# Two items of the expert stage change places: the one-expert item ahead of the four-expert item

## What was changed

The third and the fourth item trade places in the two tables from which every engine builds its loop, so the order of products, gathers and transfers changes for them on all engines. The experts of each item, its seats, its buffers and its number of pieces (24 for the quad, 6 for the wide one) stay as they are.

```diff
-ITEM_KINDS = ("pair", "pair", "quad", "wide", "pair", "pair", "pair", "single")
+ITEM_KINDS = ("pair", "pair", "wide", "quad", "pair", "pair", "pair", "single")
 ITEMS = len(ITEM_KINDS)
 PAIRS = ITEMS - 1
 SORTED = 12
-ITEM_EXPERTS = ((12, 13), (14, 15), (8, 9, 10, 11), (0,), (1, 2), (3, 4), (5, 6), (7,))
+ITEM_EXPERTS = ((12, 13), (14, 15), (0,), (8, 9, 10, 11), (1, 2), (3, 4), (5, 6), (7,))
 FIXED_ITEMS = 2
 ITEM_IN = [4 * len(e) for e in ITEM_EXPERTS]
 ITEM_OUT = [2 * len(e) for e in ITEM_EXPERTS]
```

## The program it belongs to

```python
scores = softmax(h @ w_router)                       # 16 experts in 4 groups
gidx = argmax(sum of the 2 best of each group)       # top-1 group
eidx = top_k(scores inside that group, 2)            # top-2 experts
gate = weights of those two, summing to 1
a = einsum('bld,edf->blef', h, w1)                   # (1024 -> 512)
b = einsum('bld,edf->blef', h, w3)                   # (1024 -> 512)
act = silu(a) * b * gate[..., None]
moe = einsum('blef,efd->bld', act, w2)               # (512 -> 1024)
x = x + g2 * moe
```

## Baseline

| | us |
|---|---|
| median of 3 | 1184.91 |
| lowest, highest | 1184.12, 1187.78 |
| profiled execution: time | 1184.12 |
| profiled execution: span | 1182.3 |
| TensorE (PE) busy in the span | 1137.2 (96%) |
| VectorE (DVE) busy | 510.8 (43%) |
| ScalarE (ACT) busy | 215.3 (18%) |

### Its profile

How to read it: one execution, slowest core, us unless ns; L and a number is a source line. 1 busy time by engine, 2 the same in 40 slices (tenths; PEclk the granted TensorE clock), 3 DMA queues, 4 the chain that set the end, 5 groups by cost and what they waited for, 6 DMA issues and landing times.

```text
span 1182.3 us, 17513 instructions
## 1 busy us (share of the span) xinstructions
PE 1137.2 (96%) x6966; PEld 878.2 (74%) x6966; DVE 510.8 (43%) x1154; ACT 215.3 (18%) x452; POOL 41.2 (3%) x83
## 2 busy tenths in 40 slices
PE   6999999999999989999989999999999999999996
PEld 5688888878887757666458888887888875666653
DVE  2469867666637111111243886653153641111113
ACT  3341113231030101120124111323201210000011
POOL 1001200000000000000000111000000000000000
PEclk9999999999999989999999999999999999999998
DMA  9658946545698999999745687443338899999991
GB/s 382 269 214 308 326 158 240 206 151 220 248 421 356 413 420 420 421 420 420 319 199 196 214 289 262 173 166 114 135 143 347 357 389 420 422 421 420 422 416 54
DMA packets 55799, 351.51 MB, mean 297 GB/s; under 512 B 6960, under 2 KB 7136, under 8 KB 18336
## 3 DMA queue, kind: packets, MB, share of 16 engines
q1 hardware_dynamic: 51552, 337.75, 72.0%
q0 software_dynamic: 4160, 12.58, 3.0%
HBM read 346.08 MB, written 2.65 MB: 295 GB/s over the span
## 4 chain that ended last, share of the span: by engine, by line
PE 90%; DMA 6%; DVE 2%; ACT 1%; issue 1%; SPq 0%; DVEq 0%; ACTq 0%
PE bank L811 26%; PE bank L1107 15%; PE bank L1146 8%; PE bank L991 7%; PE bank L1087 5%; PE bank L1012 5%; PE bank L806 5%; PE bank L1187 4%; PE bank L822 3%; DMA ring<-in_weights 3%; DMA ring<-in_experts 2%; DMA lent<-in_experts 1%; PE bank L735 1%; PE bank L1122 1%; PE bank L1063 1%
## 5 line engine op out<-in xcount | busy, mean ns | idle before, releaser
L811 PE MATMUL bank<-h,ring 128*128 128x256 f32 x1472 | 324.8, 380 | 0.0
L811 PEld LDWEIGHTS bank<-h,ring 128*128 128x128 f32 x1472 | 277.4, 190 | 40.1 <-issue 3.2
L1775 DVE SCALAR_TENSOR_TENSOR ring<-ring 128x1024 f32<-128x1024 f32 x128 | 151.7, 1222 | 13.2 <-DMA ring<-in_mod_weights 4.9
L1107 PE MATMUL bank<-ring,gates 128*64 128x256 f32 (+2 forms) x1216 | 131.4, 388 | 2.3 <-ACT gates L1615 2.3
L1107 PEld LDWEIGHTS bank<-ring,gates 128*64 128x64 f32 (+2 forms) x1216 | 87.0, 135 | 37.7 <-ACT gates L1615 2.8
L1107 PE MATMUL bank<-lent,gates 128*64 128x256 f32 (+2 forms) x704 | 82.9, 393 | 10.4 <-DMA ring<-in_experts 8.6
L1107 PEld LDWEIGHTS bank<-lent,gates 128*64 128x64 f32 (+2 forms) x704 | 54.9, 138 | 36.3 <-issue 15.3
L1695 DVE SCALAR_TENSOR_TENSOR gates<-gates,bank 128x512 f32<-128x512 f32 (+1 forms) x16 | 10.5, 655 | 141.3 <-issue 134.4
L1087 PE MATMUL bank<-uc,gates 128*128 128x128 f32 x512 | 60.4, 276 | 0.1
L2267 DVE COPY uc<-bank 128x512 f32<-128x512 f32 x14 | 9.7, 692 | 117.5 <-PE bank L1146 117.5
L1087 PEld LDWEIGHTS bank<-uc,gates 128*128 128x128 f32 x512 | 58.6, 192 | 0.7 <-DVE uc L1691 0.4
(11 more groups left out here) (270 smaller groups left out, 1129.4 us busy)
## 6 DMA issues: line engine op xcount, KB each, us to landing
ring<-in_experts SPq DMA_DIRECT2D x108, 1024.0 KB, 21.8
ring<-in_weights SPq DMA_DIRECT2D x93, 1024.0 KB, 6.9
lent<-in_experts SPq DMA_DIRECT2D x84, 1024.0 KB, 20.5
ring<-in_mod_weights SPq DMA_DIRECT2D x64, 512.0 KB, 5.0
lent<-in_weights SPq DMA_DIRECT2D x3, 1024.0 KB, 24.5
lent<-lent POOLq DMA_DIRECT2D x48, 32.0 KB, 5.0
cst<-in_consts POOLq DMA_DIRECT2D x1, 1345.0 KB, 11.6
x<-in_x_in SPq DMA_DIRECT2D x1, 1024.0 KB, 4.9
```

The costliest lines, as they stand in the source:

```text
L811: last = pe.matmul(bank[b][:, c * TOK:(c + 1) * TOK], w[:, k, c * P:(c + 1) * P], h[:, k, :], start=(k == 0), stop=(k == KT - 1))
L1107: last = pe.matmul(bank[b][rows, half * 256:half * 256 + 256], hgat[:, k, rows], w[j][:, k, :], start=(k == 0), stop=(k == KT - 1), skip_g ...
L1775: last = dve.scalar_tensor_tensor(out, w, 0.5, cond_wide[:, c, :], ALU.mult, ALU.mult, accum_out=mod_all[:, of, row, c:c + 1])
```

## Forecast, written ahead of the run

It took TensorE and the transfers as nearly level in the expert stage; gains at the quad, mostly given back through a new transfer hole, summed to about +0.4 us, so 1185.3 us, range 1180.0 to 1190.0.

## On the chip

New time over old: 1.0057, so slower.

The changed kernel takes 1192.98 us (median of 11; 1187.79 to 1197.68) beside 1185.43 us (median of 11) for the kernel before: a ratio of 1.0057, 95% interval 1.0043 to 1.0072. It is slower, by 5 to 8.5 us, where no change was forecast. The profiled execution took 1191.6 us, with a span of 1189.7 us.

The account below looks back on a forecast made before the run.

Parts of the forecast that it names:

- What bounds the stage: Expert stage: TensorE and the transfers nearly level; TensorE waits once, 4.1 to 4.5 us, while transfers never pause there (419 GB/s).
- a new hole in the stream of transfers: Behind the wide item: only 14 buffers exist, so transfers stand idle about 5 us and later pieces land that much later.
- The size of the hole: Idle time of the transfers behind the wide item, put at about 5 us.
- one pause between the 38th piece and the buffer for the 39th: 38th piece lands near 1011, the 39th's buffer frees about 1013.6; with 4.7 us to landing, transfers idle about 5 us.
- The pieces of the four-expert item would be there: Quad's input products: transfers get ahead during the wide item, so no wait; about 5.5 us less in layer 1, 7 in layer 0.
- the old wait: TensorE's wait in the quad's input products before the change: 4.1 us in layer 1, 4.5 in layer 0.
- The wait in its outputs: Quad's outputs, 8 pieces in 7 us: TensorE waits about 4 us there, and again in the pairs.
- The sum: Both expert stages: layer 0 at -1 to 0 us, layer 1 at about +1, together about +0.4 us.
- a larger hole: Transfers behind the wide item: a hole of 8 us gives about 1190 us; slower by over 0.3% had chance 0.22.

## Review

### Why the forecast of no change was wrong

**The main cause.** The changed kernel is 0.57% (about 6.8 us) slower because the transfers, which set the pace of the expert stage, lose 7.6 us of transfer in each layer at and behind the one-expert item. That item uses only 4 pieces of 1 MB in its 14 us of input products, and the transfers bring one in 2.5 us; when it comes first, they fill all 14 buffers and must wait until TensorE frees one. Nothing makes this up: in layer 1 the last piece lands 7.1 us later, counted from the start of the stage. The order of before had the four-expert item there, which uses 16 pieces in 14 us, and its transfers ran at 419 GB/s without a gap. One buffer more cut the gap by 2.2 us in a layer and the kernel's time by 4.6 us, while it left the time of the kernel before where it was (ratio 1.0007, at best 1.1 us shorter by the interval); with one less the changed kernel was 6.5 us slower still.

**What bounds the stage: right.** The forecast said that TensorE and the transfers are nearly level, that the wait of 4.1 to 4.5 us at the four-expert item would go, and that a new hole in the stream of transfers would take back what this gives. All three happened. The Trainium skill, page "Perfetto Trace Analysis", section "Optimization Strategy", says that repeated gaps on the engine that ought to be saturated can mean too little local memory for the next tile. The trace agrees, though the gap comes only once in a layer: the queue's waits were for pieces to be used up (7.3 us the longest), and the gap shrank from 7.6 to 5.4 us with a buffer more.

**The size of the hole: too small, and this is the step that failed.** It was put at about 5 us, as one pause between the 38th piece and the buffer for the 39th. That pause came out as forecast: from 1013 to 1019 us the trace misses 4.9 us of transfer. Two losses beside it had no term in the sum. The transfers were held back already before the pause: each of the four pieces ahead of it was started only when one piece of the one-expert item had been used, every 3.5 us, where a full stream brings one in 2.5 us, so that 1005 to 1013 misses 1.8 us. And a second break at 1025 to 1030, 338 GB/s, came while the first quarter of the four-expert item was being used: 1.0 us. Together 7.6 us. The three stretches in the kernel after:

```profile
1005.00:1013.00 8.00, 8.00 (x58) 7.34 (x58) 2.07 (x3) 1.42 (x3) 0.00 (x0) 1.00 0.87 328
1013.00:1019.00 6.00, 6.00 (x30) 2.00 (x32) 0.00 (x0) 1.36 (x3) 0.00 (x0) 1.00 0.24 78
1025.00:1030.00 5.00, 5.00 (x100) 3.00 (x94) 0.00 (x0) 0.00 (x0) 0.00 (x0) 1.00 0.89 338
```

**The pieces of the four-expert item would be there: wrong.** The forecast took the old wait as gone and put nothing in its place. Its last 4 pieces were themselves behind the hole, and TensorE waited 1.3 us (layer 0) and 2.1 us (layer 1) for them.

**The wait in its outputs: right, slightly low.** Forecast about 4 us, measured 5.4 and 4.7. The clock fell there as well, to 0.50 in the stretch 1080 to 1085, and the second half of the outputs took 6.0 us instead of 3.6. The page "TensorE: Matmul & The Clock Gate" of the Trainium skill, section "What's actually happening", says that the clock has two levels, 1.2 and 2.4 GHz; the trace agrees, with 0.50 granted behind the wait and 1.00 ahead of it. It looks like a cost of 2.4 us in each layer and is none: with 19 products of ones put into the wait, to keep TensorE busy, the clock stayed at 1.00, the half took 3.64 us, and the kernel took the same time (ratio 1.0057 again), because the next pieces had not landed.

**The sum.** In layer 0 the old wait and its slow clock had cost 7.3 us (the input products of the four-expert item took 21.4 us, 14.0 of them work). The new places cost 1.4 us in its inputs and 8.1 in its outputs: 9.5 - 7.3 = +2.2, measured +2.1, forecast -1 to 0. In layer 1 the old cost was 6.2 us, that of two items, and the new one 2.3 + 7.3 + 0.7: +4.1, measured +4.2, forecast +1. A hole of 7.5 us instead of 5 moves all pieces behind it by 2.5 us in each layer; that is 5 us of the 5.9 by which the two stages came out above the forecast (+6.3 instead of +0.4). The forecast named a larger hole as the way to a slower kernel, but with 1190 us for 8 us of it, about 5 us above the kernel before; the two stages lost 6.3 us to a hole of 7.6.

### What to carry to other kernels

Where a ring of buffers feeds a stage whose items use few pieces and many in turn, count at each item how far ahead the transfers may run: the pieces used so far plus the number of buffers. A light item placed where the transfers have already caught up turns its length into idle transfers, and if these set the pace, the idle time comes back as a wait at the next heavy item, here 50 us later. A wait that is seen at the heavy item may be the cheaper of the two, as it leaves the transfers running.

### What the runs showed of the hardware

Transfers of 1 MB that SyncE started every 3.5 us landed 6.7 to 7.7 us after their issue, and the stream ran at 336 GB/s; one started into an empty stream landed after 4.6 us, where a full stream brings one every 2.5 us. In the router's products of both orders the clock fell for a varying time (in layer 1 the granted clock was 0.70 and 0.96 in the two stretches from 925 to 935 us before, 0.56 and 0.76 after), and the same 16 instructions took from 1.94 to 3.58 us; two single profiles can differ by 1.6 us in this part with the same order of the items.
